# Reading x by channels for the later pairs of tiles: a scaled copy instead of a transpose, and two w_out groups ahead of the next pair

## The chip, the cores and the metric

The kernel runs on all 8 cores of one Trainium2 chip. Each core computes one batch row on its own; nothing is exchanged between cores. The metric is the device time in microseconds (us) of the slowest core. Matmuls run on TensorE (PE in the profile), elementwise work on VectorE (DVE), ScalarE (ACT) and GpSimd (POOL); SyncE (SP) and POOL issue the transfers.

## The reference

What matters of it, for one batch row of 4096 tokens and 1024 channels:

```python
shift, scale, gate = jnp.split(mod, 3, axis=-1)        # mod from c, one row of channels
h = rmsnorm(x, g_norm) * (1.0 + scale[:, None]) + shift[:, None]
z = h @ w_in                                           # pv, pg, q, k, v, gg, a_low, two merge gates
y_pool = mixed * pool_scale * silu(pg)                 # causal pooling of pv, then a grouped product
y_gla = rmsnorm(o, g_gla_head) * silu(gg)              # o: gated linear attention of q, k, v
merged = sigmoid(mg_pool) * (y_pool @ w_pool_out) + sigmoid(mg_gla) * (y_gla @ w_gla_out)
y = rmsnorm(x + gate[:, None] * (merged @ w_out), g_final)
```

The rmsnorm of x divides each token by the root of its own mean square over the channels.

## The kernel before

The 4096 tokens are worked in four pairs of tiles p = 0 to 3, a tile having T = 512 tokens (1024 tokens a pair). For every pair all weight blocks (512 columns of 8 x 128 rows) pass once through five slots in SBUF. The order of all work is one list of steps written out by `all_stages()`; every engine walks this same list and does its own part of each step, waiting on semaphores. A step that writes PSUM has a bank from `plan_banks()`: the bank used longest ago, of four banks in the middle of a pair and of all eight from the first wgo step on until the next pair's gg.

A pair goes like this. `front(p)` has al, up, ln, scan (the decay of the attention) and the 16 v steps; then q and k; `middle(p)` has gg, pv, pg, mgp, wpo and mgg, 96 groups of dense work, with the attention's steps (kt, sc, o, d, st, nrm, ot) put in at fixed places; `back(p)` has 16 wgo steps (L454 to L457) and the first 8 of 16 wo steps (L458 to L466). The last 8 wo steps are the list `rest`, dealt out one a group in the front of the next pair. Most steps with a weight block are 8 matmuls of 128x512.

For wgo, DVE multiplies the bank by a gate into one of three buffers `tmp` (L773) and POOL adds that to `t1` (L874), counted by semaphore mrg. A wo step of tokens s reads all eight channel blocks of `t1` of its tile, so wo 0 waits for the adds of wgo 0 to 7 and wo 8 for those of wgo 8 to 15 (L460). DVE adds the wo bank to a row of x (L785); when a row is whole, ACT squares it (fs), POOL takes the root and DVE scales it (fy, L788), and SP stores it and loads the row that takes its buffer.

x of the next pair is made ready meanwhile. From dense group 54 on, SP loads 128 tokens at a time (L898), ACT squares them with a sum (xs, L513), POOL computes the inverse root (L829, L831), DVE multiplies into bf16 `xn` (xm, L649). Eight xb steps in the back, after every second wgo, each transpose 8 blocks of 128x128 on PE (L393), and DVE writes `hT` from PSUM with times `g1c` plus `shc` (L657), channels on partitions. al and v then read `hT` (L404, L422). The first pair does the same with ACT copying out of PSUM, and is scaled later.

In pair 0 DVE also multiplies w_out by the gate of adaLN, 16 wog steps (L778), of which 8 lie beside wgo 0 to 7.

Of the kernel before, what the change touches and what calls it, by code (L numbers as in the profile page):

```python
# [13 lines left out]
D = 1024  # L14
# [13 lines left out]

PER = dict(xb=8, al=2, up=8, v=16, q=8, k=8, gg=16, pv=16, pg=16, mgp=16, wpo=16, mgg=16, wgo=16, wo=16,
           kt=8, sc=8, ot=8, o=8, d=8, fold=16, ga=2, ada=8)  # L30
# [142 lines left out]
def build_nc():  # L173
# [43 lines left out]
    with ExitStack() as es:  # L217
# [3 lines left out]
        def view(t, b0, shape, dt):  # L221
# [9 lines left out]
            elif len(shape) == 3:  # L231
# [130 lines left out]
        def _(pe):  # L362
# [8 lines left out]
            for key in order:  # L371
# [15 lines left out]
                if st == "xb":  # L387
# [3 lines left out]
                    for kk in range(2):  # L391
                        for s in range(4):
                            m = pe.transpose(out=pT[:, kk, s * 128:(s + 1) * 128], in_=xn[4 * a + s][:, (2 * kp + kk) * 128:(2 * kp + kk + 1) * 128], identity=ident[:, :])  # L393
                    m.then_inc(S["xb_ps"], 1)
                elif st == "ada":
                    pe.wait_ge(ada_in[i], 16)
# [5 lines left out]
                elif st == "al":  # L402
                    if p:
                        pe.wait_ge(S["xb_sb"], 8 * p + 4 * i + 4)  # L404
                    else:
                        pe.wait_ge(S["mod"], 8)
                        pe.wait_ge(S["wal_in"], 16)
# [10 lines left out]
                elif st == "v":  # L418
                    cb, s = divmod(i, 8)
                    sl = slot_ready(pe, p, f"v{cb}")  # L420
                    if p:
                        pe.wait_ge(S["xb_sb"], 8 * p + 4 * (s // 4) + 4)  # L422
                    for k in range(8):
# [80 lines left out]
        def _(act):  # L504
# [3 lines left out]
            for key in order:  # L508
                st, p, i = key
                n = n_of(key)  # L510
                if st == "xs":
                    act.wait_ge(x_in[i], 16 * (p + 1))
                    act.activation(out=xn[i], in_=xt[i % 2] if p else x0[i], func=AF.Square, accum_out=xss[:, i:i + 1]).then_inc(S["x_sq"], 1)  # L513
                elif st == "xb" and p == 0:
                    a, kp = divmod(i, 4)
                    act.wait_ge(S["xb_ps"], n)
                    act.copy(out=hT[a][:, 2 * kp:2 * kp + 2, :], in_=bk(key).bitcast(BF16).rearrange("p (k t) -> p k t", k=2)).then_inc(S["xb_sb"], 1)
                elif st == "al":
                    act.wait_ge(S["al_ps"], n)
                    if p:  # L520
                        act.wait_ge(S["xb_ps"], 8 * p + 8)
                    act.copy(out=alT[i], in_=bk(key)).then_inc(S["al_sb"], 1)
                elif st == "up":
                    a, h = divmod(i, 4)
                    act.wait_ge(S["up_ps"], n)
                    act.wait_ge(S["xb_ps"], 8 * p + 8)
                    act.activation(out=gcum[a][:, h, :], in_=bk(key), func=AF.Exp, scale=-1.0, bias=cols[:, 32 + h:33 + h]).then_inc(S["up_sb"], 1)
# [92 lines left out]
        def _(dve):  # L620
# [22 lines left out]
            for key in order:  # L643
# [3 lines left out]
                if st == "xm":  # L647
                    dve.wait_ge(S["x_rs"], n)
                    dve.tensor_scalar(out=xn[i], in0=xt[i % 2] if p else x0[i], scalar1=xrs[:, i:i + 1], scalar2=None, op0=ALU.mult).then_inc(S["x_xn"], 1)  # L649
                elif st == "xb" and p:  # L650
                    a, kp = divmod(i, 4)
                    dve.wait_ge(S["xb_ps"], n)
                    dve.wait_ge(S["mgg_ps"], 16 * p)
                    pT = bk(key).bitcast(BF16).rearrange("p (k t) -> p k t", k=2)
                    for kk in range(2):
                        k = 2 * kp + kk
                        m = dve.tensor_scalar(out=hT[a][:, k, :], in0=pT[:, kk, :], scalar1=g1c[:, k:k + 1], scalar2=shc[:, k:k + 1], op0=ALU.mult, op1=ALU.add)  # L657
                    m.then_inc(S["xb_sb"], 1)
                elif st == "ada":
# [230 lines left out]
        def _(sp):  # L890
# [6 lines left out]
            def load_x(p, s):  # L897
                sp.dma_start(out=xt[s % 2] if p else x0[s], in_=x_d[p * 1024 + s * 128:p * 1024 + (s + 1) * 128, :]).then_inc(x_in[s], 16)  # L898

            sp.dma_start(out=cols[:, :], in_=cols_d).then_inc(S["cols_in"], 16)  # L900
            for s in range(8):
                load_x(0, s)
            for key in order:
# [11 lines left out]
                elif st == "yp" and i == 15 and p + 1 < NP:  # L915
                    sp.wait_ge(S["yp"], n)
                    sp.wait_ge(S["h_in"], n)
                    sp.wait_ge(S["h_out"], 8 * p + 8)
                    load_x(p + 1, 0)
                    load_x(p + 1, 1)  # L920
# [13 lines left out]
                elif st == "wog" and i % 8 == 7:  # L934
                    cb = i // 8
                    sp.wait_ge(S["wog"], n)
                    sp.dma_start(out=scr[2 + cb], in_=slots[num[(0, f"wo{cb}")] % NSLOT][:, :, :].rearrange("p k n -> p (k n)")).then_inc(wo_out[cb], 16)
                elif st == "xm" and p and i + 2 < 8:
                    sp.wait_ge(S["x_xn"], n)
# [32 lines left out]
def make_in_maps(inputs, cores):  # L972
# [31 lines left out]
```

## Time and profile before

| What | Value |
|---|---|
| Median of 3 runs | 1270.63 us (1270.6 to 1271.07) |
| The profiled execution | 1270.67 us, span of its slowest core 1269.1 us |
| Spans of the 8 cores | 1266.0 to 1269.1 us |
| PE busy | 1223.7 us, 96% of the span |
| DVE, ACT, POOL busy | 607.8, 500.4, 353.9 us |
| Moved by DMA | 148.47 MB, mean 117 GB/s |

A row of a timeline has the start from the beginning of the span, the length, the engine, the source line, the operation, out<-in, the shape, and in brackets how long the engine had sat idle and who released it. Rows of successive like instructions are merged (x16). Ends of matmuls are modelled and overlap the next start, so lengths on PE are best taken from one start to the next.

### The profile page before, as it was taken

What the parts mean: (1) busy time and instruction counts of PE and PEld (TensorE: products, weight loads), DVE (VectorE), ACT (ScalarE), POOL (GpSimd) and SP (SyncE); (2) the same over time, 40 slices, a digit from 0 to 9 for tenths busy, and PEclk for the clock granted to TensorE, in tenths of its full rate; (3) what the DMA queues carried; (4) which work ended last, traced back from release to release, by engine and by line L of the source; (5) the groups of instructions that cost most, each with busy time, mean ns of one, the idle gap of its engine ahead of it and who ended that gap; (6) DMA issues with size and microseconds to landing.
All of it is one profiled execution on the core that took longest, in us unless ns stands there. A gap on an engine that the chain in (4) does not pass through costs nothing.

```text
span 1269.1 us, 22089 instructions; the slowest of 8 cores (1266.0 to 1269.1 us)
## 1 busy us (share of the span) xinstructions
PE 1223.7 (96%) x6576; PEld 599.2 (47%) x6576; DVE 607.8 (48%) x992; ACT 500.4 (39%) x1062; POOL 353.9 (28%) x534
## 2 busy tenths in 40 slices
PE   1899999999999999999999999999999999999997
PEld 1445554454444455454444454545444445555443
DVE  3453565446573146362565226544357324635135
ACT  4162445342154445534035344544215444542402
POOL 6000344214420045221431015421342004521043
PEclk9999999999999999999999999999999999999999
DMA  9996822796379314752178633454237931383103
GB/s 207 169 169 108 185 36 67 152 197 147 78 189 219 84 34 68 147 136 84 34 174 178 179 67 67 76 142 117 67 72 188 217 73 34 68 183 67 67 1 133
DMA packets 29504, 148.47 MB, mean 117 GB/s; under 512 B 4368, under 2 KB 4560, under 8 KB 18384
## 3 DMA queue, kind: packets, MB, share of 16 engines
q0 software_dynamic: 12544, 78.22, 37.3%
q1 hardware_dynamic: 16848, 68.84, 16.1%
q8 instruction: 60, 0.98, 0.3%
q14 instruction: 52, 0.43, 0.1%
HBM read 204.29 MB, written 20.97 MB: 177 GB/s over the span
## 4 chain that ended last, share of the span: by engine, by line
PE 91%; DMA 4%; DVE 1%; POOL 1%; issue 1%; ACT 0%; POOLq 0%; DVEq 0%; ACTq 0%; SPq 0%
PE ps L368 66%; PE ps L465 9%; PE ps L424 8%; DMA yp<-w_ada 3%; PE ps L500 1%; PE ps L487 1%; PE ps L488 1%; PE ps L494 1%; DMA rw<-x 1%; PE ps L393 1%; POOL t L874 1%; PE ps L442 1%; PE ps L417 1%; PE ps L477 1%; PE ps L471 1%
## 5 line engine op out<-in xcount | busy, mean ns | idle before, releaser
L368 PE MATMUL ps<-hT,slot 128*128 128x512 bf16 x2944 | 652.7, 379 | 1.1 <-ACT t L586 0.9
L368 PEld LDWEIGHTS ps<-hT,slot 128*128 128x128 bf16 x2944 | 285.5, 98 | 329.1 <-issue 2.4
L797 POOL DMA_DIRECT2D slot<-w_blocks x70 | 43.1, 616 | 403.8 <-PE ps L368 285.7
L465 PE MATMUL ps<-slot,t 128*128 128x512 bf16 x512 | 119.8, 379 | 3.3 <-POOL t L874 3.3
L368 PE MATMUL ps<-sgg,slot 128*128 128x512 bf16 x512 | 117.7, 379 | 0.0
L368 PE MATMUL ps<-yp,slot 128*128 128x512 bf16 x512 | 113.9, 379 | 0.0
L424 PE MATMUL ps<-slot,hT 128*128 128x512 bf16 x456 | 104.9, 379 | 0.0
L874 POOL TENSOR_TENSOR t<-t,tmp 128x512 bf16<-128x512 bf16 x64 | 76.4, 1195 | 100.7 <-DVE tmp L773 100.7
L617 ACT ACTIVATE junkf<-yo 128x1024 bf16<-128x1024 f32 x27 | 28.4, 1052 | 141.4 <-DVE yo L785 141.4
L685 DVE TENSOR_TENSOR rqk<-ps,rw 128x512 bf16<-128x512 f32 x64 | 44.2, 691 | 82.8 <-PE ps L368 57.7
L752 DVE SCALAR_TENSOR_TENSOR G_f<-G_f,decay,ps 128x256 f32<-128x256 f32 x128 | 53.0, 477 | 61.3 <-PE ps L494 61.2
L465 PEld LDWEIGHTS ps<-slot,t 128*128 128x128 bf16 x512 | 49.7, 98 | 64.9 <-issue 5.7
L773 DVE TENSOR_TENSOR tmp<-ps,yp 128x512 f32<-128x512 f32 x64 | 44.2, 691 | 70.0 <-PE ps L368 63.6
L368 PEld LDWEIGHTS ps<-yp,slot 128*128 128x128 bf16 x512 | 49.8, 98 | 56.8
L862 POOL TENSOR_TENSOR yp<-rw 128x512 bf16<-128x512 f32 x64 | 73.5, 1162 | 11.0 <-ACT rw L577 11.0
L368 PEld LDWEIGHTS ps<-sgg,slot 128*128 128x128 bf16 x512 | 49.2, 98 | 55.5
L743 DVE TENSOR_TENSOR scs<-ps,trimask 128x512 bf16<-128x512 f32 x32 | 22.1, 689 | 111.0 <-PE ps L477 111.0
L424 PEld LDWEIGHTS ps<-slot,hT 128*128 128x128 bf16 x456 | 43.9, 98 | 55.3 <-issue 3.4
L738 DVE TENSOR_TENSOR t<-ps,t 128x512 bf16<-128x512 f32 x64 | 44.2, 690 | 48.0 <-PE ps L368 48.0
L609 ACT ACTIVATE S_bf<-G_f,decay 128x256 bf16<-128x256 f32 x128 | 54.5, 496 | 29.0 <-DVE G_f L752 29.0
L591 ACT ACTIVATE yp<-ps 128x512 bf16<-128x512 f32 x64 | 37.6, 594 | 71.2 <-PE ps L368 71.0
L785 DVE TENSOR_TENSOR yo<-ps,yo 128x512 f32<-128x512 f32 x54 | 37.3, 690 | 51.7 <-PE ps L465 41.1
(123 smaller groups left out, 1321.7 us busy)
## 6 DMA issues: line engine op xcount, KB each, us to landing
slot<-w_blocks POOLq DMA_DIRECT2D x70, 1024.0 KB, 11.7
rw<-x SPq DMA_DIRECT2D x29, 512.0 KB, 7.9
yo<-x SPq DMA_DIRECT2D x27, 512.0 KB, 6.9
y<-yo SPq DMA_DIRECT2D x27, 512.0 KB, 5.6
slot<-wscr SPq DMA_DIRECT2D x12, 1024.0 KB, 5.2
y<-rw SPq DMA_DIRECT2D x5, 512.0 KB, 2.7
rv<-x SPq DMA_DIRECT2D x4, 512.0 KB, 7.9
rqk<-x SPq DMA_DIRECT2D x4, 512.0 KB, 12.7
```

The lines of the kernel that those rows point to most:

```text
L368: m = pe.matmul(bk(key), lhsT=slot[:, k, j * 128:(j + 1) * 128], rhs=rhs3[:, k, :], start=(k == 0), stop=(k == 7))
L424: m = pe.matmul(bk(key), lhsT=hT[s // 4][:, k, (s % 4) * 128:(s % 4 + 1) * 128], rhs=sl[:, k, :], start=(k == 0), stop=(k == 7))
L465: m = pe.matmul(bk(key), lhsT=t1[s // 4][:, k, (s % 4) * 128:(s % 4 + 1) * 128], rhs=sl[:, k, :], start=(k == 0), stop=(k == 7))
L591: act.activation(out=ypool[a][:, j, :], in_=bk(key), func=AF.Sigmoid).then_inc(S["mgg_sb"], 1)
L609: m = act.activation(out=S_bf[:, h, :], in_=G_f[:, h, :], func=AF.Copy, scale=decay[:, p % 2, h, i:i + 1])
L685: dve.tensor_tensor(out=(qd if st == "q" else kinv)[:, i, :], in0=bk(key), in1=edge[m % 4], op=ALU.mult).then_inc(S[st + "_sb"], 1)
L738: dve.tensor_tensor(out=t1[a][:, j, :], in0=bk(key), in1=t1[a][:, j, :], op=ALU.mult).then_inc(S["wpo_sb"], 1)
L752: m = dve.scalar_tensor_tensor(out=G_f[:, h, :], in0=G_f[:, h, :], scalar=decay[:, pp % 2, h, pi:pi + 1], in1=pD[:, h * 256:(h + 1) * 256] ...
L773: dve.tensor_tensor(out=tmp[q % 3][:, :], in0=bk(key), in1=ypool[a][:, j, :], op=ALU.mult).then_inc(S["wgo_sb"], 1)
L797: pool.dma_start(out=slots[num[(p, b)] % NSLOT][:, :, :].rearrange("p k n -> p (k n)"), in_=wb_d[WROW[b]]).then_inc(slot_in["cast", num[(p ...
L862: pool.tensor_tensor(out=ypool[a][:, j, :], in0=pl[i % 3], in1=spg[i % 4], op=ALU.mult).then_inc(S["yp"], 1)
L874: pool.tensor_tensor(out=t1[a][:, j, :], in0=t1[a][:, j, :], in1=tmp[tmp_no[key] % 3][:, :], op=ALU.add).then_inc(S["mrg"], 1)
```

## The change

For pairs 1 to 3, x is also given transposed (`x_t`, laid out by the host), and `hT` is no longer made by transposes. The token loads, squares and roots stay. The factors per token are spread over all partitions: DVE writes two diagonal matrices of the eight inverse roots of a tile, in bf16 a high and a low part (xd), PE multiplies a matrix of ones by both (rb, two matmuls a tile), and ACT copies the result to `xrb`. In the back, SP loads 128 channels by 1024 tokens at a time, DVE multiplies them by `g1c` and by `xrb` (xc, two instructions), and ACT adds `shc` in place (two more). In pair 0 the eight xc steps stand after wgo 6 and after the first seven pairs of wgo and wo; in pairs 1 and 2 after every second wgo and every second pair of them. al and v of the next pair wait for all eight. Two wo groups now stand ahead of the first al.

```diff
 def middle(p):
-            at.setdefault(56 + 5 * s, []).append(("xm", p + 1, s))
+            at.setdefault(56 + 5 * s, []).append(("xd", p + 1, s))
+        for a in range(2):
+            at.setdefault(73 + 20 * a, []).append(("rb", p + 1, a))
...
 def back(p):
-        if p + 1 < NP and j % 2:
-            out.append(("xb", p + 1, j // 2))
+        if p + 1 < NP and (j == 6 if p == 0 else j % 2 == 0):
+            out.append(("xc", p + 1, 0 if p == 0 else j // 2))
...
-        if p + 1 < NP and i % 2:
-            out.append(("xb", p + 1, 4 + i // 2))
+        if p + 1 < NP and p == 0 and i < 7:
+            out.append(("xc", p + 1, 1 + i))
+        elif p + 1 < NP and i % 2 == 0:
+            out.append(("xc", p + 1, 4 + i // 2))
...
 def all_stages():
-            if n and rest:
+            if n == 0 and rest:
+                out += rest.pop(0) + rest.pop(0)
+            elif rest:
                 out += rest.pop(0)
...
+        xrb = [view(r_w, 8192 + 2048 * a, (T,), F32) for a in range(2)]
+        xch = [view(r_qk, 4096 * i, (2 * T,), F32) for i in range(4)]
...
         # TensorE
+                elif st == "rb":
+                    pe.wait_ge(S["x_lo"], 8 * (p - 1) + 4 * i + 4)
+                    pe.matmul(bk(key), lhsT=ones[:, :], rhs=dhi.rearrange("p a b -> p (a b)"), start=True, stop=False)
+                    pe.matmul(bk(key), lhsT=ones[:, :], rhs=dlo.rearrange("p a b -> p (a b)"), start=False, stop=True).then_inc(S["rb_ps"], 1)
...
         # al and v, p > 0
-                        pe.wait_ge(S["xb_sb"], 8 * p + 4 * i + 4)
+                        pe.wait_ge(S["xb_sb"], 8 * p + 8)
...
         # ScalarE
+                elif st == "xc":
+                    act.wait_ge(S["x_raw"], n - 8)
+                    for a in range(2):
+                        m = act.activation(out=hT[a][:, i, :], in_=hT[a][:, i, :], func=AF.Identity, bias=shc[:, i:i + 1])
+                    m.then_inc(S["xb_sb"], 1)
...
         # VectorE
+                elif st == "xd":
+                    dve.wait_ge(S["x_rs"], n)
+                    if i == 4 or (i == 0 and p > 1):
+                        dve.wait_ge(S["rb_ps"], 2 * (p - 1) + i // 4)
+                    dve.tensor_scalar(out=dhi[:, i % 4, :], in0=ident[:, :], scalar1=xrs[:, i:i + 1], scalar2=None, op0=ALU.mult).then_inc(S["x_hi"], 1)
+                    dve.wait_ge(S["x_hi"], n - 8)
+                    dve.scalar_tensor_tensor(out=dlo[:, i % 4, :], in0=ident[:, :], scalar=xrs[:, i:i + 1], in1=dhi[:, i % 4, :], op0=ALU.mult, op1=ALU.subtract).then_inc(S["x_lo"], 1)
+                elif st == "xc":
+                    dve.wait_ge(xc_in[i % 4], 16 * (2 * (p - 1) + i // 4 + 1))
+                    dve.wait_ge(S["rb_sb"], 2 * p)
                     dve.wait_ge(S["mgg_ps"], 16 * p)
+                    for a in range(2):
+                        m = dve.scalar_tensor_tensor(out=hT[a][:, i, :], in0=xch[i % 4][:, a * T:(a + 1) * T], scalar=g1c[:, i:i + 1], in1=xrb[a], op0=ALU.mult, op1=ALU.mult)
+                    m.then_inc(S["x_raw"], 1)
...
         # SyncE
+                elif st == "xc" and i + 4 < 8:
+                    sp.wait_ge(S["x_raw"], n - 8)
+                    load_channels(p, i + 4)
+                elif st == "o" and i == 7 and p + 1 < NP:
+                    sp.wait_ge(S["o_ps"], n)
+                    for k in range(4):
+                        load_channels(p + 1, k)
```

## Rows read from the trace of the kernel before

**Rows 1.** The page: the chain that ended last, share of the span by engine.
```profile
PE 91%; DMA 4%; DVE 1%; POOL 1%; issue 1%; ACT 0%; POOLq 0%; DVEq 0%; ACTq 0%; SPq 0%
```

**Rows 2.** Waits of PE: us in total, times, longest.
```profile
PE ps L465 <- POOL t L874: 3.3, 5, 0.9
```

**Rows 3.** Timeline of PE in the back of pair 1.
```profile
601.06 3.62 PE L368 MATMUL ps<-sgg,slot 128*128 128x512 bf16 x16
604.51 0.61 PE L393 MATMUL ps<-ident,rw 128*128 128x128 bf16 x8
604.96 3.62 PE L368 MATMUL ps<-sgg,slot 128*128 128x512 bf16 x16
...
616.66 1.89 PE L368 MATMUL ps<-sgg,slot 128*128 128x512 bf16 x8
618.92 1.89 PE L465 MATMUL ps<-slot,t 128*128 128x512 bf16 x8 [0.38 <-POOL t L874]
```

**Rows 4.** Timeline of PE: back of pair 0, first wo.
```profile
314.06 1.89 PE L368 MATMUL ps<-sgg,slot 128*128 128x512 bf16 x8
316.88 1.89 PE L465 MATMUL ps<-slot,t 128*128 128x512 bf16 x8 [0.93 <-POOL t L874]
```

**Rows 5.** Timeline of PE: back of pair 3, where no xb stands.
```profile
1203.13 15.70 PE L368 MATMUL ps<-sgg,slot 128*128 128x512 bf16 x72
1219.65 1.89 PE L465 MATMUL ps<-slot,t 128*128 128x512 bf16 x8 [0.82 <-POOL t L874]
...
1243.83 1.89 PE L465 MATMUL ps<-slot,t 128*128 128x512 bf16 x8
1246.54 13.97 PE L465 MATMUL ps<-slot,t 128*128 128x512 bf16 x64 [0.82 <-POOL t L874]
```

**Rows 6.** Timeline of DVE, back of pair 1: from wgo's bank to hT.
```profile
604.92 0.69 DVE L773 TENSOR_TENSOR tmp<-ps,yp 128x512 f32<-128x512 f32 x1 [1.03 <-PE ps L368]
605.53 0.99 DVE L657 TENSOR_SCALAR hT<-ps,g1c,shc 128x512 bf16<-128x512 bf16 x2
```

**Rows 7.** Timeline of POOL, back of pair 1: adds of wgo 1 and wgo 7.
```profile
605.82 1.16 POOL L874 TENSOR_TENSOR t<-t,tmp 128x512 bf16<-128x512 bf16 x1 [0.56 <-DVE tmp L773]
...
617.51 1.16 POOL L874 TENSOR_TENSOR t<-t,tmp 128x512 bf16<-128x512 bf16 x1 [0.56 <-DVE tmp L773]
```

**Rows 8.** Lines L725, L572 by source: ns min/median/max of DVE's and ACT's nearest operations.
```profile
L725 DVE SCALAR_TENSOR_TENSOR rw<-rw x50: 691/693/694, 144.8 to 1113.9; 128x512 f32<-128x512 f32 x50
...
L572 ACT COPY rw<-ps x64: 562/586/590, 142.6 to 1108.2; 128x512 f32<-128x512 f32 x64
```

**Rows 9.** Timelines of DVE, then POOL: an add of POOL issued during a wog.
```profile
301.13 0.68 DVE L778 TENSOR_TENSOR slot<-slot,gate_bc 128x512 bf16<-128x512 bf16 x1
...
301.43 1.40 POOL L874 TENSOR_TENSOR t<-t,tmp 128x512 bf16<-128x512 bf16 x1 [1.67 <-DVE tmp L773]
```

**Rows 10.** Timelines of POOL, then DVE: a subtraction of DVE issued during a product of POOL.
```profile
452.74 1.15 POOL L862 TENSOR_TENSOR yp<-rw 128x512 bf16<-128x512 f32 x1 [1.51 <-ACT rw L577]
...
453.06 1.37 DVE L712 TENSOR_TENSOR rw<-rw 128x512 f32<-128x512 f32 x1
```

**Rows 11.** Timelines of POOL, then DVE: root issued under two operations of DVE in a row.
```profile
669.36 0.55 POOL L881 TENSOR_TENSOR rsy<-rsy,mhalf 128x1 f32<-128x1 f32 x1
...
681.28 1.42 POOL L881 TENSOR_TENSOR rsy<-rsy,mhalf 128x1 f32<-128x1 f32 x1
...
681.00 1.29 DVE L788 SCALAR_TENSOR_TENSOR yo<-yo,rsy,gfin_bc 128x1024 f32<-128x1024 f32 x1 [0.81 <-POOL rsy L881]
682.20 1.22 DVE L673 TENSOR_TENSOR_SCAN rw<-cmask,rw 128x512 f32<-128x512 bf16 x1
```

**Rows 12.** Stretch of pair 1's back: busy us of PE, PEld, DVE, ACT, POOL; clock, DMA.
```profile
608.00:647.00 39.00, 38.62 (x227) 19.02 (x225) 20.86 (x34) 3.45 (x6) 19.27 (x20) 1.00 0.28 64
```

**Rows 13.** Timeline of DVE, front of pair 2: wo 10's row of x.
```profile
660.64 0.69 DVE L785 TENSOR_TENSOR yo<-ps,yo 128x512 f32<-128x512 f32 x1 [2.85 <-DMA yo<-x]
```

More of the change, by code:

```diff
@@ L27 @@
 COPIES = ("pv0", "pv1", "wo0", "wo1")
-PER = dict(xb=8, al=2, up=8, v=16, q=8, k=8, gg=16, pv=16, pg=16, mgp=16, wpo=16, mgg=16, wgo=16, wo=16,
+PER = dict(xb=8, rb=2, al=2, up=8, v=16, q=8, k=8, gg=16, pv=16, pg=16, mgp=16, wpo=16, mgg=16, wgo=16, wo=16,
            kt=8, sc=8, ot=8, o=8, d=8, fold=16, ga=2, ada=8)
@@ L180, in build_nc @@
     x_d = din("x", [NTOK, D])
+    xt_d = din("x_t", [NP, 8, 128, 2 * T])
     cols_d = din("cols", [128, 36])
@@ L236, in build_nc @@
         ident = sb("ident", [128, 128], BF16)
+        ones = sb("ones", [128, 128], BF16)
         trimask = sb("trimask", [128, 128], BF16)
@@ L297, in build_nc @@
         rows = [yo[m % NYO][:, :] if m < 8 * NP - 5 else view(r_w, 4096 * (m - 8 * NP + 5), (D,), F32) for m in range(8 * NP)]
+        xrb = [view(r_w, 8192 + 2048 * a, (T,), F32) for a in range(2)]
+        dhi = view(r_w, 12288, (4, 128), BF16)
+        dlo = view(r_w, 13312, (4, 128), BF16)
+        xch = [view(r_qk, 4096 * i, (2 * T,), F32) for i in range(4)]
+        xjunk = view(r_w, 14336, (D,), BF16)
         ps_bc, bg_bc = yo[0], yo[2]
@@ L318, in build_nc @@
         x_in = [es.enter_context(nc.semaphore(f"x_in{j}")) for j in range(8)]
+        xc_in = [es.enter_context(nc.semaphore(f"xc_in{j}")) for j in range(4)]
         r_in = [es.enter_context(nc.semaphore(f"r_in{j}")) for j in range(NYO + 5)]
@@ L348, in taken @@
                     eng.wait_ge(S["g_up"], n_of(old))
+                elif old[0] == "rb":
+                    eng.wait_ge(S["rb_sb"], n_of(old) - 2)
                 elif old[0] != "v":
@@ L421, in _ @@
                     if p:
-                        pe.wait_ge(S["xb_sb"], 8 * p + 4 * (s // 4) + 4)
+                        pe.wait_ge(S["xb_sb"], 8 * p + 8)
                     for k in range(8):
@@ L512, in _ @@
                     act.wait_ge(x_in[i], 16 * (p + 1))
-                    act.activation(out=xn[i], in_=xt[i % 2] if p else x0[i], func=AF.Square, accum_out=xss[:, i:i + 1]).then_inc(S["x_sq"], 1)
+                    if p and i:
+                        act.wait_ge(S["x_sq"], n - 1)
+                    act.activation(out=xjunk if p else xn[i], in_=xt[i % 2] if p else x0[i], func=AF.Square, accum_out=xss[:, i:i + 1]).then_inc(S["x_sq"], 1)
                 elif st == "xb" and p == 0:
@@ L517, in _ @@
                     act.copy(out=hT[a][:, 2 * kp:2 * kp + 2, :], in_=bk(key).bitcast(BF16).rearrange("p (k t) -> p k t", k=2)).then_inc(S["xb_sb"], 1)
+                elif st == "xc":
[3 more added lines that the diff above has]
+                    m.then_inc(S["xb_sb"], 1)
+                elif st == "rb":
+                    act.wait_ge(S["rb_ps"], n - 2)
+                    act.copy(out=xrb[i], in_=bk(key)).then_inc(S["rb_sb"], 1)
                 elif st == "al":
@@ L520, in _ @@
                     if p:
-                        act.wait_ge(S["xb_ps"], 8 * p + 8)
+                        act.wait_ge(S["xb_sb"], 8 * p + 8)
                     act.copy(out=alT[i], in_=bk(key)).then_inc(S["al_sb"], 1)
@@ L648, in _ @@
                     dve.wait_ge(S["x_rs"], n)
[L649 to L652, printed above, removed]
-                    dve.wait_ge(S["mgg_ps"], 16 * p)
[L654 to L658, printed above, removed]
+                    dve.tensor_scalar(out=xn[i], in0=x0[i], scalar1=xrs[:, i:i + 1], scalar2=None, op0=ALU.mult).then_inc(S["x_xn"], 1)
+                elif st == "xd":
[8 more added lines that the diff above has]
+                    dve.wait_ge(S["rb_sb"], 2 * p)
+                    dve.wait_ge(S["mgg_ps"], 16 * p)
+                    for a in range(2):
+                        m = dve.scalar_tensor_tensor(out=hT[a][:, i, :], in0=xch[i % 4][:, a * T:(a + 1) * T], scalar=g1c[:, i:i + 1], in1=xrb[a], op0=ALU.mult, op1=ALU.mult)
+                    m.then_inc(S["x_raw"], 1)
                 elif st == "ada":
@@ L794, in _ @@
             pool.memset(to, 1.0).then_inc(S["pool_set"], 1)
+            pool.memset(ones[:, :], 1.0)
             def cast(p, b):
@@ L898, in load_x, with load_channels @@
                 sp.dma_start(out=xt[s % 2] if p else x0[s], in_=x_d[p * 1024 + s * 128:p * 1024 + (s + 1) * 128, :]).then_inc(x_in[s], 16)
+            def load_channels(p, k):
+                sp.dma_start(out=xch[k % 4], in_=xt_d[p, k]).then_inc(xc_in[k % 4], 16)
             sp.dma_start(out=cols[:, :], in_=cols_d).then_inc(S["cols_in"], 16)
@@ L918, in _ @@
                     sp.wait_ge(S["h_out"], 8 * p + 8)
+                    sp.wait_ge(S["l_out"], 6 * p + 6)
                     load_x(p + 1, 0)
@@ L937, in _ @@
                     sp.dma_start(out=scr[2 + cb], in_=slots[num[(0, f"wo{cb}")] % NSLOT][:, :, :].rearrange("p k n -> p (k n)")).then_inc(wo_out[cb], 16)
-                elif st == "xm" and p and i + 2 < 8:
-                    sp.wait_ge(S["x_xn"], n)
+                elif st == "xd" and i + 2 < 8:
+                    sp.wait_ge(S["x_sq"], n)
                     load_x(p, i + 2)
+                elif st == "xc" and i + 4 < 8:
[5 more added lines that the diff above has]
+                        load_channels(p + 1, k)
                 elif st == "fy":
@@ L992, in make_in_maps @@
         m["x"] = f(inputs["x"][b])
+        m["x_t"] = f(m["x"].reshape(NP, 2 * T, 8, 128).transpose(0, 2, 3, 1))
         m["cols"] = f(np.concatenate([col(f(inputs["c"][b]))] + rest, axis=1))
```

4 lines of the change are left out of this document (2 added, 2 removed).

## The prediction

> **What bounds the kernel now.** First the page: the chain that ended last is 91% PE [rows 1], so what ends on PE's path counts and the rest counts only where it makes PE wait. Then PE's waits: the step that waits for POOL is wo, 3.3 us in all [rows 2]. Then the timeline of PE in a back. A group of 8 matmuls of 128x512 takes 1.73 us (two in 3.45) and one xb step 0.45 us (604.51 to 604.96) [rows 3]. The gaps in front of wo 0 are best taken from start to start: 618.92 less 616.66 less 1.73 is 0.53 us in pair 1, and 1.09 in pair 0 [rows 3, 4]. In pair 3, whose back has no xb, it is 0.99 (nine groups of 1.73 from 1203.13), and a second gap of 0.98 stands ahead of wo 8, where wo 8 follows straight on wo 7 [rows 5]. This back already has the shape that the change gives to the other three.
>
> **Why those gaps stand.** wo 0 needs the add of wgo 7, and only wgo 8 lies between. From rows: wgo 1 has been issued by 604.51 and DVE reads its bank at 604.92, so 0.41 after the issue; POOL's add starts 0.90 after DVE's (605.82); it takes 1.16; and wo 0 starts 0.25 after the end of the last (617.51 plus 1.16 to 618.92) [rows 3, 6, 7]. Together 2.72 us against 1.73 of cover: 0.99. An xb step in between was 0.45 more cover.
>
> **What is removed.** 24 xb steps of 0.45 us: -10.7 us on PE. In the middle DVE's xm goes for two small operations, and PE's rb comes two groups after the last factor is due; the nearest DVE operations are ready with several us in hand at that point, so I take no wait.
>
> **What is added on PE.** Six rb steps of two matmuls at 1.73 / 8 = 0.216 us: +2.6 us. Also 64 rows of ones from POOL at the start, beside waits: nothing, at most 0.2.
>
> **What is added beside PE.** ACT gets 16 additions a boundary, nearest row 0.59 us each [rows 8]: 9.4 us in a stretch where ACT is busy 3.45 of 39 us [rows 12]: hidden, unless xc 7 ends less than some 1.5 us before al; it stands four PE groups (6.9 us) ahead. ACT's squares of finished rows queue behind them, by a few tenths. The 4 MB of channels a boundary fall where the DMA engines are busy 0.28 of the time [rows 12]; four loads are started at the end of o 7, some 18 us before the first is used. Hidden; if they were late, DVE would hold wgo's banks.
>
> DVE's xc is two operations with both tensors in SBUF, 0.69 us each [rows 8], 0.61 from issue to issue as in a row of others (604.92 to 605.53) [rows 6]; the old pair took about 0.9. That looks like +0.3 us, but it isn't the cost. The old one read PSUM. POOL's add at 605.82, under the old pair that began at 605.53, has its 1.16 us [rows 6, 7]. Beside an operation of DVE with two SBUF tensors they don't: an add issued at 301.43, under a wog that ends at 301.81, ends at 302.83, 1.02 after the wog [rows 9]. The other way round, a subtraction issued at 453.06 under a product of POOL that ends at 453.89 ends at 454.43, 0.54 after it, with 1.37 us for 0.69 [rows 10]. So the two take turns. Who goes next when DVE has two in a row? A root of POOL, 0.55 us alone, is issued at 681.28 under an operation of DVE that ends at 682.29, while DVE's next is issued at 682.20; the root ends at 682.70, in the middle of that next one [rows 11]. POOL gets in between. For an add, which reads all along, I take it that DVE's second then waits for the add's end; this is the one step that no row shows in full.
>
> By the Trainium skill (SBUF, State Buffer, section Who interferes with whom) the one of the two that issues first holds a shared pair of ports for its whole instruction and the other fully blocks. Read literally, a blocked add would need all of its 1.16 us after the release where the row has 1.02, and a blocked DVE operation 0.69 where it has 0.54; the sum below would be some 3 us higher, about 1278.5. I go by the rows.
>
> **wo 0 in pairs 1 and 2.** xc stands after wgo 0, 2, 4, 6. Times from the issue end of wgo 0: drain 0.40; xc a issued 1.01, ends 1.70; add 0 was issued at 1.31, so it ends at 2.72; xc b at 3.26; drain of wgo 1 starts 3.19 instead of 2.13. From then on one round for two groups is: drain to add 0.91, add 1.16, xc a 0.54, add 1.02, xc b 0.54, less 0.08 by which the next is issued early: 4.1 us, where PE makes two groups in 3.46. Drains of wgo 3, 5, 7 start at 7.3, 11.4, 15.5. The add of wgo 7 ends at 15.5 + 0.91 + 1.16 = 17.6, wo 0 starts at 17.8, and PE was ready at 8 x 1.73 = 13.8. Gap 4.0 instead of 0.53: +3.5 each, +7.0. Eight banks cover the lag, so PE waits nowhere earlier.
>
> **wo 0 in pair 0.** Only xc 0 lies there, between wgo 6 with its wog and wgo 7. From the issue end of wgo 6: drain 0.40, wog to 1.7, add 6 to 2.7, xc a to 3.25, xc b to 3.9, drain of wgo 7 from 3.8, next wog to 5.1, add 7 to 6.1, wo 0 at 6.4 against 3.5: gap 2.9 instead of 1.09, +1.8.
>
> **wo 8.** It is moved ahead of al, v and the last xb: only wo 7 covers the add of wgo 15. That is the second gap of rows 5, 0.98, plus xc 7 ahead of wgo 15's drain. In pairs 1 and 2 the drain slips by under 0.1: 1.05 each. In pair 0 xc 6 and 7, with a scaling of a row between, leave DVE about 0.95 late: 1.9. Before there was none: +4.0. Moving two wo groups brings row stores and the weight loads behind wo 14 and 15 two groups earlier in SP's and POOL's queues; nothing waits for those.
>
> **Sum.** -10.7 + 2.6 + 7.0 + 1.8 + 4.0 = +4.7 us. On the profiled execution (span 1269.1, time 1270.67, 1.6 outside it) that is 1275.3 us; the median of the runs shown is 0.04 lower, nothing beside this.
>
> **Rivals.** (a) DVE's two operations in a row keep the port and POOL waits for both. Then xc is 1.3 us in one piece, a round fits in 3.46, wo 0's gap is 1.3 in pairs 1 and 2 (+1.5) and 2.3 in pair 0 (+1.2), wo 8 is +3.6: -10.7 + 2.6 + 6.3 = -1.8, 1268.9 us. For it: the pair is issued back to back; against: the root of rows 11. (b) The multiplication of two float32 tensors doesn't hold POOL back at all. The gaps are those of rows 5 with DVE's plain queue: wo 0 1.1 (pairs 1, 2) and 1.7 (pair 0), wo 8 1.05 and 1.2, together +5.0: -3.1, 1267.6 us, faster. Against it are rows 9 and 10. (c) A transfer becomes the wait on top of the forecast. Before, DVE already stood 2.85 us for the row of x that wo 10 adds to [rows 13], and with it all drains behind. wo 10 now comes about 3 us earlier and its load doesn't, so DVE stands about 6 us; the bank is wanted again eight steps on (al, v, wo, up, v, wo, up, v), some 7.9 us after wo 10. By this PE just isn't held; a load 1 us later gives +1 us a boundary, 1278.3. The point between the forecast and (a) is a round of 3.46 us: above it DVE and POOL fall behind at every second wgo, below it they catch up. (b) is the rival on the other side of no change.
>
> **How the numbers follow.** Forecast 0.60, (a) 0.16, (b) 0.13, (c) 0.08, others 0.03. The range reaches from (b) to (c): 1267.6 to 1279.0. What can be told from no change here is about 0.2%, 2.5 us. Faster by more: most of (b), 0.12. Slower by more: the forecast without its low tail, and (c), 0.67. Within: (a) and that tail, 0.21.
>
> **What would show it.** In the changed profile: adds of wgo in backs 1 and 2 alternating with xc, one of each xc pair about 1.6 us long instead of 0.69; wgo's drains falling behind by 0.65 us a round; PE's waits for POOL at wo growing from 3.3 us to about 15, in eight places, the largest near 4. If xc pairs are 1.3 us and adds 2.0, (a) holds; if neither is stretched, (b). If PE waits for an rb, for al behind ACT, or DVE for a channel load, one of the steps costed at nothing is wrong. The sum is wrong by most if the take-over between two operations of DVE doesn't go to a long add.

## The result, and the profile after

The changed kernel takes 1281.92 us (median) where the kernel before takes 1270.85 in the same comparison: the ratio is 1.0087, with a 95% interval of 1.0072 to 1.0102. It is slower by 11 us. The forecast was 1275.3 with a range up to 1279.0. The profiled execution took 1281.92 us; its slowest core is core 4 with a span of 1280.4, and the eight spans are 1276.4 to 1280.4. All times and ratios here and below are medians of undisturbed runs alone, as in some executions the cores of one die run at a lower clock and take longer.

The page of the changed kernel, its busy times and its chain (before: [rows 1]):

```profile
PE 1217.0 (95%) x6279; PEld 591.0 (46%) x6396; DVE 624.3 (49%) x1016; ACT 534.7 (42%) x1116; POOL 351.1 (27%) x535
...
PE 90%; DMA 3%; issue 3%; DVE 2%; POOL 1%; ACT 0%; DVEq 0%; POOLq 0%; SPq 0%; ACTq 0%
```

PE is busy 6.7 us less than the 1223.7 of before, and the span is 11.3 longer. So PE stands, and its waits say for whom (us in total, times, longest; before: [rows 2]):

```profile
PE ps L486 <- POOL t L911: 16.2, 8, 3.8
```

The timeline of PE in the backs of pairs 0, 1 and 2 (before: [rows 3, 4]):

```profile
298.45 15.70 PE L385 MATMUL ps<-sgg,slot 128*128 128x512 bf16 x71
317.04 0.94 PE L486 MATMUL ps<-slot,t 128*128 128x512 bf16 x2 [2.89 <-POOL t L911]
...
320.34 2.00 PE L385 MATMUL ps<-sgg,slot 128*128 128x512 bf16 x8
...
346.85 5.30 PE L486 MATMUL ps<-slot,t 128*128 128x512 bf16 x16 [2.06 <-POOL t L911]
352.08 0.61 PE L431 MATMUL ps<-hT,wal 128*32 128x512 bf16 x8
...
605.25 15.70 PE L385 MATMUL ps<-sgg,slot 128*128 128x512 bf16 x71
624.76 1.01 PE L486 MATMUL ps<-slot,t 128*128 128x512 bf16 x2 [3.82 <-POOL t L911]
...
627.95 1.24 PE L385 MATMUL ps<-sgg,slot 128*128 128x512 bf16 x5
...
650.40 1.89 PE L486 MATMUL ps<-slot,t 128*128 128x512 bf16 x8
653.33 3.61 PE L486 MATMUL ps<-slot,t 128*128 128x512 bf16 x16 [1.04 <-POOL t L911]
656.87 0.61 PE L431 MATMUL ps<-hT,wal 128*32 128x512 bf16 x8
...
909.67 15.70 PE L385 MATMUL ps<-sgg,slot 128*128 128x512 bf16 x71
929.18 1.01 PE L486 MATMUL ps<-slot,t 128*128 128x512 bf16 x2 [3.81 <-POOL t L911]
...
932.55 3.09 PE L385 MATMUL ps<-sgg,slot 128*128 128x512 bf16 x8
935.47 0.81 PE L486 MATMUL ps<-slot,t 128*128 128x512 bf16 x3
```

Two things are to be seen. The first is the gaps. Nine groups of 1.73 us from 605.25 end at 620.82, and wo 0 starts at 624.76: 3.9 us, the same in pair 2, and 3.0 in pair 0. Ahead of wo 8 it is 653.33 less 650.40 less 1.73, that is 1.20, in pair 1; worked out alike it is 2.22 in pair 0 and 1.12 in pair 2. Together 15.4 us.

The second is what stands behind the gaps. From the start of wo 0 to the start of the next group there are 3.19 us in pair 1 (624.76 to 627.95), 3.30 in pair 0 and 3.37 in pair 2, where a group of eight takes 1.73; in pair 2 the next one takes another 2.92. Behind the gap of wo 8 in pair 0 two groups take 5.23 (346.85 to 352.08) instead of 3.46. The table by stretches gives the granted clock (the number after the engines' busy times; then DMA share and GB/s) behind three of these gaps, with ordinary stretches beside them:

```profile
318.00:321.00 3.00, 2.79 (x8) 1.11 (x8) 0.28 (x1) 0.00 (x0) 0.00 (x0) 0.57 0.79 329
...
605.00:621.00 16.00, 15.89 (x73) 7.04 (x72) 13.62 (x15) 4.60 (x7) 9.24 (x8) 1.00 0.65 156
625.00:628.00 3.00, 2.78 (x8) 1.06 (x8) 0.00 (x0) 0.00 (x0) 0.63 (x1) 0.54 0.15 60
628.00:650.00 22.00, 21.89 (x102) 9.94 (x103) 14.08 (x21) 6.08 (x10) 9.46 (x11) 1.00 0.35 75
...
929.00:934.00 5.00, 4.59 (x11) 1.76 (x13) 1.07 (x2) 0.00 (x0) 1.04 (x1) 0.50 0.18 69
```

1.00 is 2.4 GHz and 0.50 is 1.2 GHz: where PE has stood for 3 to 4 us, it starts again at or near half its clock. Behind the 2.22 us ahead of wo 8 in pair 0 the granted clock is 0.72 from 347 to 349 and 0.62 from 349 to 352, and behind the gaps of 1.20 and 1.12 us the groups have their 1.73 us. Against 1.73 us a group, the loss over the six gaps is 1.57, 1.46, 1.64 and 1.19 us behind wo 0 and 1.77 behind wo 8 of pair 0: 7.6 us on core 4.

Now DVE and POOL in the same back, which make the gaps:

```profile
610.22 1.30 DVE L809 TENSOR_TENSOR tmp<-ps,yp 128x512 f32<-128x512 f32 x2
611.44 1.37 DVE L693 SCALAR_TENSOR_TENSOR hT<-rqk,g1c,rw 128x512 bf16<-128x512 f32 x1
612.73 1.65 DVE L693 SCALAR_TENSOR_TENSOR hT<-rqk,g1c,rw 128x512 bf16<-128x512 f32 x1
614.31 1.28 DVE L809 TENSOR_TENSOR tmp<-ps,yp 128x512 f32<-128x512 f32 x2
...
628.90 1.40 DVE L693 SCALAR_TENSOR_TENSOR hT<-rqk,g1c,rw 128x512 bf16<-128x512 f32 x2
```

```profile
611.10 1.16 POOL L911 TENSOR_TENSOR t<-t,tmp 128x512 bf16<-128x512 bf16 x1 [1.36 <-DVE tmp L809]
612.22 1.62 POOL L911 TENSOR_TENSOR t<-t,tmp 128x512 bf16<-128x512 bf16 x1
615.19 2.73 POOL L911 TENSOR_TENSOR t<-t,tmp 128x512 bf16<-128x512 bf16 x2 [1.35 <-DVE tmp L809]
```

A pair of xc takes 2.94 us beside the adds (611.44 to 614.38), and 1.40 us in the same trace where no add of POOL falls into it (628.90). The ends show the turns: the first add ends at 612.26 and the first xc 0.55 us later (612.81), the second add 1.03 us after that (613.84), the second xc 0.54 us after that (614.38). A round of two groups is 614.31 less 610.22: 4.09 us, where PE makes them in 3.46.

### The profile page after: what moved, and what is told of

It reads as the page before. It is cut to its first block, busy times and chain, and to the rows that moved or that the text cites. A ratio compares the mean times of both kernels' runs of the same rounds, so it can differ in the third digit from the quotient of the medians.

```text
span 1280.4 us, 21801 instructions; the slowest of 8 cores (1276.4 to 1280.4 us)
## 1 busy us (share of the span) xinstructions
PE 1217.0 (95%) x6279; PEld 591.0 (46%) x6396; DVE 624.3 (49%) x1016; ACT 534.7 (42%) x1116; POOL 351.1 (27%) x535
## 4 chain that ended last, share of the span: by engine, by line
PE 90%; DMA 3%; issue 3%; DVE 2%; POOL 1%; ACT 0%; DVEq 0%; POOLq 0%; SPq 0%; ACTq 0%
PE ps L385 66%; PE ps L486 8%; PE ps L445 8%; DMA yp<-w_ada 3%; DVE hT L693 1%; PE ps L521 1%; PE ps L508 1%; PE ps L515 1%; PE ps L509 1%; DVE tmp L809 1%; POOL t L911 1%; PE ps L498 1%; PE ps L492 1%; PE ps L463 1%; PE ps L438 0%
## 5 line engine op out<-in xcount | busy, mean ns | idle before, releaser
L385 PE MATMUL ps<-hT,slot 128*128 128x512 bf16 x2877 | 642.0, 379 | 4.0 <-ACT t L617 0.2
L486 PE MATMUL ps<-slot,t 128*128 128x512 bf16 x497 | 124.0, 393 | 17.5 <-POOL t L911 16.2
L911 POOL TENSOR_TENSOR t<-t,tmp 128x512 bf16<-128x512 bf16 x64 | 79.1, 1242 | 103.1 <-DVE tmp L809 102.6
L899 POOL TENSOR_TENSOR yp<-rw 128x512 bf16<-128x512 f32 x64 | 73.4, 1162 | 11.1 <-ACT rw L608 10.3
L544 ACT ACTIVATE hT<-hT,shc 128x512 bf16<-128x512 bf16 x48 | 32.0, 714 | 102.2 <-DVE hT L693 102.2
```

Source lines behind the costliest of these rows:

```text
L385: m = pe.matmul(bk(key), lhsT=slot[:, k, j * 128:(j + 1) * 128], rhs=rhs3[:, k, :], start=(k == 0), stop=(k == 7))
L486: m = pe.matmul(bk(key), lhsT=t1[s // 4][:, k, (s % 4) * 128:(s % 4 + 1) * 128], rhs=sl[:, k, :], start=(k == 0), stop=(k == 7))
L899: pool.tensor_tensor(out=ypool[a][:, j, :], in0=pl[i % 3], in1=spg[i % 4], op=ALU.mult).then_inc(S["yp"], 1)
L911: pool.tensor_tensor(out=t1[a][:, j, :], in0=t1[a][:, j, :], in1=tmp[tmp_no[key] % 3][:, :], op=ALU.add).then_inc(S["mrg"], 1)
```

## The experiments

Three batches of four kernels, each measured beside the kernel before, whose median moved between 1270.65 and 1271.02 us from batch to batch. Where no base is named, a kernel is built on the changed one.

**e1_fill: the gaps filled with idle matmuls.**

```diff
 elif st == "wo":
+    if p + 1 < NP and i in (0, 8):
+        for _r in range(12 if i == 0 else 4):
+            pe.matmul(bk(key), lhsT=ones[:, :], rhs=cmask[:, :], start=True, stop=True)
     pe.wait_ge(S["mrg"], 16 * p + 8 * (s // 4) + 8)
```

> The changed kernel with idle matmuls (ones by cmask, never read) on PE ahead of the wait for the adds: 12 before wo 0 (2.6 us) and 4 before wo 8 (0.9 us) at each of the three boundaries. They add 10.4 us of work to PE, all of it inside gaps of 3.0, 4.0, 4.0 and 2.2, 1.2, 1.1 us. Theory (the clock of TensorE falls to half after the gaps and costs 7.6 us of the changed kernel's time): the granted clock stays at 1.00 through the backs and the time falls to about 1274.5 us. Rival (PE is slow after the gaps for another reason, weights or transfers): the slow groups stay, 1282 us or more.

Measured: 1275.4 us, ratio 1.0039 (1.0024 to 1.0054). PE in the back of pair 1:

```profile
616.80 2.75 PE L483 MATMUL ps<-cmask,ones 128*128 128x512 bf16 x12
620.78 1.89 PE L489 MATMUL ps<-slot,t 128*128 128x512 bf16 x8 [1.23 <-POOL t L914]
622.51 1.89 PE L385 MATMUL ps<-sgg,slot 128*128 128x512 bf16 x8
```

PE does 48 matmuls more, 10.4 us of work without use, and the kernel is 6.5 us faster. wo 0 starts as late after wgo 8 as before (620.78 less 616.80), but takes 1.73 us and not 3.19. The adds come no earlier; only the clock has changed. The 6.5 us stand against the 7.6 counted on core 4.

**e2_root_in_psum: the roots are read from PSUM.** xc then has one tensor in SBUF and not two.

```diff
-    dve.scalar_tensor_tensor(..., scalar=g1c[:, i:i + 1], in1=xrb[a], ...)
+    dve.scalar_tensor_tensor(..., scalar=g1c[:, i:i + 1], in1=bk(("rb", p, a)), ...)
```

rb moves behind wgo 0, ScalarE's copy goes, and two banks stay with the roots until xc 7.

> The changed kernel, but the roots spread over the partitions stay in PSUM and xc reads them there, so that each of its operations has one tensor in SBUF and one in PSUM; rb moves behind wgo 0, and six banks are left to the rest. Theory (xc and POOL's adds take turns at a port as both of xc's tensors are in SBUF): xc pairs are 1.3 us, adds 1.16; the gap before wo 0 falls from 4.0 to about 1.1 us in pairs 1 and 2 and from 3.0 to about 2 in pair 0, wo 8's to 1.1 to 1.4; with the clock's 7.6 us or most of it gone too, 1266 to 1269 us. Rival (DVE is behind by its own work or waits for channels): gaps stay near 4, 1282 us. If the gaps go but the clock falls all the same: about 1274.

Measured: 1278.49 us, ratio 1.0065 (1.0049 to 1.0081). DVE and POOL no longer take turns, but most of the lost time is still there, and the expected 1266 to 1269 us were missed. The waits of PE, and its timeline near wgo 15 of pair 1:

```profile
PE ps L490 <- POOL t L912: 8.4, 8, 2.0
PE ps L389 <- DVE hT L694: 7.9, 3, 2.8
```

```profile
642.13 1.89 PE L490 MATMUL ps<-slot,t 128*128 128x512 bf16 x8
646.56 1.89 PE L389 MATMUL ps<-sgg,slot 128*128 128x512 bf16 x8 [2.54 <-DVE hT L694]
```

The waits for POOL fell from 16.2 to 8.4 us, and a wait on hT stands in their place. The bank used longest ago is the one just given back by the roots, and wgo 15 takes it while xc 7 still reads it. That is a fault of this experiment and says nothing on the change, so the next run takes it out:

**e5_psum_fixed: the same, but a bank of the roots counts as just used when xc 7 is done.**

```diff
 if key[0] == "xc" and key[2] == 7:
+    for b in pinned:
+        used[b] = t
     pinned.clear()
```

> As e2_root_in_psum (the roots stay in two PSUM banks, so that DVE's xc reads PSUM), but a bank that held a root counts as just used when xc 7 is done, so that the last wgo steps don't take the bank that xc 7 still reads. If e2's missing gain was its own new wait (PE on hT, 7.9 us in 3 places, with the clock falling behind it): that wait is gone, gaps of wo 0 stay near 2.1, 1.2, 1.2 us, wo 8's near 1.1, and the time is 1266 to 1269 us, at or below the kernel before. If something else of the new way of reading x costs the time (the channel loads, ACT's additions), it stays near 1278.

Measured: ratio 0.9989 (0.9979 to 1.0), 1269.56 us, half a microsecond outside what was expected. DVE and then POOL in the back of pair 1:

```profile
612.59 1.40 DVE L696 SCALAR_TENSOR_TENSOR hT<-rqk,g1c,ps 128x512 bf16<-128x512 f32 x2
...
612.88 1.17 POOL L914 TENSOR_TENSOR t<-t,tmp 128x512 bf16<-128x512 bf16 x1 [0.21 <-DVE tmp L812]
```

The pair of xc takes 1.40 us in place of 2.94, and an add issued in its middle (612.88) has its 1.17. The gaps of wo 0 are 2.1, 1.2 and 1.2 us by starts, those of wo 8 1.5, 1.2 and 1.1: 7.1 us less than in the changed kernel. The time is 12.4 less; with the shorter gaps go the slow groups behind them: the changed kernel had 7.6 us of them, and here one stands alone, behind the 2.1 us of pair 0. So the second operand in SBUF is what costs the change most of what it lost. The Trainium skill (SBUF, State Buffer, section Who interferes with whom) states that an instruction of VectorE with two SBUF inputs contends with a GpSimd instruction that reads SBUF, and that one with at most one does not; both traces agree, with 2.94 and 1.40 us.

**e3_placed: xc 0 after wgo 1, the others beside wo 0 to 4.**

```diff
-if p + 1 < NP and (j == 6 if p == 0 else j % 2 == 0):
-    out.append(("xc", p + 1, 0 if p == 0 else j // 2))
+if p + 1 < NP and j == 1:
+    out.append(("xc", p + 1, 0))
 ...
+out += [("xc", p + 1, k) for k in {0: (1, 2), 1: (3, 4), 2: (5,), 3: (6,), 4: (7,)}.get(i, ())]
```

> The changed kernel with xc at other places only: xc 0 after wgo 1, 1 and 2 after wgo 8, 3 and 4, 5, 6, 7 after the next four, in all three boundaries. Beside wo, POOL has one add in 3.46 us instead of two. Theory: turns cost nothing there; the gap before wo 0 is about 1.0 us in pairs 1 and 2 and 1.3 in pair 0, before wo 8 about 1.0, none long enough for the clock: about 1266 us. Rival (cost is in xc itself wherever it stands): gaps move to wo 8, 1275 or more.

Measured: 1268.0 us, ratio 0.9979 (0.9969 to 0.9989): 13.9 us faster than the changed kernel and a little faster than the one before, with xc's operands as they were but xc in another place, where POOL has one add in two groups. Most of the gaps are 1.0 to 1.2 us; that of wo 0 in pair 0 is 2.98 on the slowest core, and the clock fell behind it (wo 0 takes 3.06 us). That one, expected at 1.3, and the groups behind it are why it is 2 us over what was expected.

**e4_before_wout_first and e6_al_first: two w_out groups ahead of al, done and undone.** The first is the kernel before with this part alone, the second the changed kernel without it.

```diff
-if n and rest:
+if n == 0 and rest:
+    out += rest.pop(0) + rest.pop(0)
+elif rest:
     out += rest.pop(0)
```

> The kernel before with one part of the change alone: two wo groups ahead of the next pair's first al. Theory: wo 8 has only xb 7 and wo 7 between it and the add of wgo 15, 2.17 us of cover for 2.72, so a new gap of 0.55 us at three boundaries: +1.6 us, 1272.4. Rival (it costs nothing, the add is long done): 1270.8.

> The changed kernel with the two w_out groups back behind al, one part of the change undone. Theory (wo 8 ahead of al is a loss: its gaps of 2.2, 1.2 and 1.1 us and pair 0's 1.8 us at the lower clock): PE's waits at wo 8 vanish, al and v don't wait for xc 7 by more than a few tenths, 1277 to 1279 us. Rival (al would wait for DVE's late xc and ACT's addition, which the two groups cover): waits of al for hT of over 1.5 us a boundary, 1282 us or more.

Measured: e4 1272.34 us, ratio 1.0013 (1.0003 to 1.0024), 1.7 us slower than the kernel before, as expected. e6 has the ratio 1.0066 (1.0041 to 1.0090), its time is 1279.3 us from only two runs (1278.8 and 1279.84), and PE's waits for POOL are 12.2 us in 5 places instead of 16.2 in 8. al and v now wait for the last hT, 1.9 us in 3 places, of which 1.23 stand in pair 0. Putting w_out first costs in both kernels: 1.7 us alone, about 2.6 with the rest of the change. The intervals of e6 and of the changed kernel overlap, so the second figure is less sure than the first.

**e8_before_shift: the kernel before, each wo step one wgo later.** So two groups cover the add of wgo 7, and not one.

```diff
-    out += [("wgo", p, 8 + i)] + first[i]
+    out += [("wgo", p, 8 + i)] + (first[i - 1] if i else [])
 ...
+out += first[7]
```

> The kernel before with only the wo steps one wgo later. What the new way of reading x is worth must be read against this kernel, not against the one before. Theory: its gaps of 1.09, 0.53, 0.53, 0.98 and 0.98 us vanish, 1266.5 us; e7_placed_shift is then faster by about the 8.1 us that PE saves (24 transposes of 0.45 less six rb of 0.43). Rival: the xb transposes already cover these, and the time stays within 1 us of the kernel before.

Measured: 1266.7 us, ratio 0.9965 (0.9952 to 0.9978). No gap above 0.5 us is left in any back. An order of two steps was worth 4.3 us in the kernel before (1271.02 in this batch), whose five gaps are 4.1 us.

**e7_placed_shift: both ideas in the changed kernel, xc further behind.** wo as in e8; xc 0 and 1 beside wo 0, the last beside wo 4.

```diff
+    out += [("xc", p + 1, k) for k in {1: (0, 1), 2: (2,), 3: (3, 4), 4: (5, 6), 5: (7,)}.get(i, ())]
```

> The changed kernel with only the order of steps in the back changed: each wo step stands one wgo later, so that two groups lie between wgo 7 and wo 0 and three between wgo 15 and wo 8, and xc stands in the first half only after the second wgo and later, where these groups cover it. Theory (what was lost is the gaps of wo 0 and wo 8 and the lower clock behind them, and nothing else of the change costs): no gap over 0.3 us and no stretch at half the clock in any back. From 1282 less 15.5 us of gaps less 7.6 us of slow groups: near 1259 us. Rival (the additions or the channel loads cost something that the gaps hide): 1264 or more, with a wait for DMA or ACT in its place.

Measured: 1282.21 us, ratio 1.0085 (1.0066 to 1.0103). The theory, that nothing but the gaps costs anything, missed by 23 us. Waits and timelines of PE, DVE and SP:

```profile
PE ps L483 <- POOL t L908: 19.5, 3, 6.9
```

```profile
653.75 5.80 PE L483 MATMUL ps<-slot,t 128*128 128x512 bf16 x16 [6.88 <-POOL t L908]
```

```profile
646.98 1.42 DVE L690 SCALAR_TENSOR_TENSOR hT<-rqk,g1c,rw 128x512 bf16<-128x512 f32 x2 [5.66 <-DMA rqk<-x_t]
```

```profile
626.68 8.00 SPq L935 DMA_DIRECT2D rqk<-x_t  x4
```

The wait is put down to POOL, but DVE is behind it, and a load behind DVE. There are four buffers for eight channel blocks, so block k + 4 is asked for when xc k is done. With all xc close together the four reloads are asked for in 8 us, up to 634.7, and DVE has the last at 646.98, 12.3 us later. DVE stands 5.7 us, with the drains of wgo and so wo 8 behind it. In the changed kernel the first reload is asked for 16 us earlier and none is waited for. These rows are of the slowest core; the eight spans are 1273.1 to 1281.8, and on the least one DVE waits 2.6 us for the same load.

**e9_psum_shift and e10_placed_shift2: the two ways without late loads.** e9 is e5_psum_fixed with wo as in e8. e10 is e3_placed with wo as in e8; against e7 it differs by the places of xc alone.

> e5_psum_fixed (roots in PSUM, xc where the change puts it, channels loaded at an even pace) with each wo step one wgo later. Theory (the change costs nothing but the gaps of wo 0 and wo 8, and e7_placed_shift lost because its crowded xc made the loads of channels late): no gap over 0.5 us in any back, no wait of DVE for a channel load, about 1259 us: the 1266.9 of e8_before_shift less the 8.1 us that PE saves. Rival (something else of the change costs): 1263 or more.

> The changed kernel with e3_placed's order of xc (xc 0 after wgo 1, the others beside wo 0 to 4) and each wo step one wgo later. Against e7_placed_shift only the places of xc differ, and with them when channels are asked for: the first reload starts some 16 us earlier. If late loads were e7's loss: its waits of 6 to 7 us at wo 8 shrink to under 2 us, pair 0's gap at wo 0 falls from e3's 2.2 us to about 0.5, and the time is 1259 to 1262 us. If e7's loss was anything else of the later wo, it stays above 1270.

Measured: e9 1259.35 us, ratio 0.9912 (0.9897 to 0.9927), with gaps of 0.6 to 0.7 us left at wo 8, where none over 0.5 was expected; e10 1257.54, ratio 0.9900 (0.9883 to 0.9916), 1.5 us under the expected range. SP and PE of e10:

```profile
605.55 17.21 SPq L937 DMA_DIRECT2D rqk<-x_t  x4
```

```profile
634.96 1.89 PE L384 MATMUL ps<-sgg,slot 128*128 128x512 bf16 x8
636.69 7.07 PE L485 MATMUL ps<-slot,t 128*128 128x512 bf16 x32
643.69 0.61 PE L430 MATMUL ps<-hT,wal 128*32 128x512 bf16 x8
```

Counted from wo 0 of the same back, the four reloads start 14.6 us earlier than in e7 (10.4 us before wo 0 and not 4.2 after it), and they spread over 17 us; no xc waits for one, and wo 6 to 9 run through without a gap. Both versions beat both kernels, e10 by 13.1 us the one before and by 24.4 the changed one. Against e8, which has the better order without the change, it is 9.2 us faster by the medians and 8.3 by the two ratios; PE's own saving, 10.7 less 2.6 or 8.1 us, fits within the intervals.

**e11_gap_short and e12_gap_long: the price of a gap alone.** The base is e8, which has none. ScalarE makes three or six idle copies after wgo 9, and wo 0 of pairs 0 to 2 waits for them.

```diff
 # ScalarE
+elif st == "wgo" and i == 9 and p + 1 < NP:
+    act.wait_ge(S["wgo_ps"], n)
+    for r in range(3):                  # 6 in e12
+        act.copy(out=junkf[:, 0:512], in_=cmask[:, :]).then_inc(S["idle"], 1)
 # TensorE, wo
+if i == 0 and p + 1 < NP:
+    pe.wait_ge(S["idle"], 3 * p + 3)
```

> The price of a gap by itself: e8_before_shift, whose backs have no gap, with wo 0 of pairs 0 to 2 made to wait for three idle copies of ScalarE (128x512) started when wgo 9 is done; nothing is left out. Expected gaps of about 2.5 us (0.4 to the first, three of 0.6 to 0.7, 0.1 to PE), 7.5 us in all. If a gap costs its own length: 1266.9 + 7.5 = 1274.4 us. If the clock falls behind it, 1.5 us more each where it falls: up to 1279.

> As e11_gap_short with six copies: gaps of about 4.6 us, 13.8 us in all. If a gap costs its own length: 1280.7 us. Theory (behind each gap of this size the clock is at its lower level for the next group or two, 1.5 to 1.8 us each): 1285 to 1286 us, with two groups at 0.43 us a matmul behind each gap.

Measured: e11 1277.46 us, e12 1286.78. By starts, all three gaps are 2.64 us in e11 and 4.76 in e12, on all cores. PE of e11 at the gaps of pairs 1 and 2, then PE of e12 at that of pair 1:

```profile
625.92 3.51 PE L468 MATMUL ps<-slot,t 128*128 128x512 bf16 x8 [2.48 <-ACT junkf L621]
629.27 0.61 PE L394 MATMUL ps<-ident,rw 128*128 128x128 bf16 x8
...
930.68 1.89 PE L468 MATMUL ps<-slot,t 128*128 128x512 bf16 x8 [2.48 <-ACT junkf L621]
932.40 0.61 PE L394 MATMUL ps<-ident,rw 128*128 128x128 bf16 x8
```

```profile
630.69 3.57 PE L468 MATMUL ps<-slot,t 128*128 128x512 bf16 x8 [4.60 <-ACT junkf L621]
634.06 1.06 PE L394 MATMUL ps<-ident,rw 128*128 128x128 bf16 x8
634.91 2.05 PE L369 MATMUL ps<-sgg,slot 128*128 128x512 bf16 x8
```

The same gap of 2.64 us has a group of 3.35 us behind it in pair 1 (625.92 to 629.27) and one of 1.72 in pair 2. Over the eight cores of this execution no slow group stands behind the three gaps on core 0 (span 1270.3 us), one on cores 1, 6 and 7 (1272.5 to 1273.1) and two on cores 2 to 5 (1272.9 to 1275.9). Behind 4.76 us a slow group stands each time, on all eight cores. Three short gaps cost 10.8 us against e8 and are 7.9 long; three long ones cost 20.1 and are 14.3 long. So on the slowest core a gap costs its own length and on average about another 1 us at 2.64 and 2 us at 4.76; by the intervals of the ratios either is known to some 0.8 us only, and the rows of the single cores are the firmer evidence.

## Why the prediction missed

Its direction was right and its size was not: +11.1 us for +4.7. Step by step:

| Step | Forecast | Measured |
|---|---|---|
| xc pair: add gets in between, round of two groups | 4.1 us | 4.09 us |
| gap of wo 0, pairs 1 and 2 | 4.0 each | 3.9 each |
| gap of wo 0, pair 0 | 2.9 | 3.0 |
| gap of wo 8, pairs 0, 1, 2 | 1.9, 1.05, 1.05 | 2.22, 1.20, 1.12 |
| wait for the row of x behind wo 10 | 6 us, PE not held | 6.32 us in pair 1, PE not held |
| ScalarE's additions, channel loads | nothing | no wait of PE or DVE for them, though an addition takes 0.71 us and not 0.59 |
| clock behind the gaps | no term | +7.6 us |

**The step that failed is the sum itself: stalls were counted as gaps only.** Its terms +7.0, +1.8 and +4.0 are lengths in which PE stands, and none says what PE does next. Four groups behind the gaps of wo 0 took 2.9 to 3.4 us instead of 1.73, and wo 8 and 9 of pair 0 together 5.23 instead of 3.46. With the term the sum is -10.7 + 2.6 + 13.3 + 7.6 = 12.8 us, where 13.3 is 15.4 less the 2.15 of before. The two spans differ by 11.3. Of the 1.5 left, some 0.7 is a wait of PE for ScalarE that was 0.9 us in the kernel before and is 0.2 in this one; the other 0.8 stands before the first back: al of pair 0 starts at 57.24 us in the kernel before and at 56.38 in this one, most of it a shorter wait for a load of w_ada (1.0 and 0.3 us). Why these two waits are shorter was not tested; the spans are from different cores (6 and 4). That the clock is the cause and not a companion is shown from two sides: filling the gaps gave 6.5 us back (e1), and making gaps where there had been none cost more than their length (e11, e12).

The kernel before couldn't show this in its backs: its longest gap there was 1.09 us [rows 4], and no slow group stands behind it. But its trace has slow matmuls at the start, where PE had stood for 17.8 and 10.5 us with little work in between:

```profile
39.22 3.15 PE L379 MATMUL ps<-slot,hT 128*128 128x512 bf16 x7 [0.31 <-DVE hT L668]
...
47.08 1.67 PE L379 MATMUL ps<-slot,hT 128*128 128x512 bf16 x7
```

The first seven take 2.94 us from start to start (39.22 to 42.16) and the later seven 1.51 (47.08 to 48.59). The granted clock is listed as 1.00 for that stretch, so there only the starts give it away, and no run tests the cause there. A forecast that opens gaps of 3 and 4 us ought to have looked for such rows and taken at least one slow group a gap, 3.45 less 1.73, as the upper end.

**The turns themselves were forecast rightly.** The row that no trace of before showed in full came out as assumed: 0.55, 1.03 and 0.54 us for the forecast's 0.54, 1.02 and 0.54. The dearer reading beside it, by which a blocked operation needs its whole time after the release (1278.5 us), is not borne out by these. The top of the range, 1279.0, is 0.7 above what (c) gives by its own sum; the result lies beyond both.

**Point (a) of the rivals, that DVE keeps the port for two in a row, fell** with the pair's 2.94 us. **(b), no contest at all, fell** in the same row, and e5 shows what it would have given with the clock in it: 1269.6, where the prediction said 1267.6. **(c), a late row of x, fell** too: DVE did stand 6.32 us and PE did not wait. A late load was in the end what sank e7, but of the channels and with a gap of 7 us; the change as it is has room there.

**Costs taken at nothing.** The two edits that the forecast took at nothing, additions and loads, are at nothing only in this order of steps, as e7 shows for the loads: with xc crowded, 4 buffers don't cover a transfer of 12 us.

## What to carry to other kernels

Price a stall of TensorE in two terms, the gap and the work behind it: here a gap of 2.6 us cost about 3.6 on average and one of 4.8 us 6.7, and gaps of about 1 us cost only themselves. When an elementwise step moves to operands in SBUF, look whether the other elementwise engine feeds TensorE at that moment; moving the step (e3) or leaving one operand in PSUM (e5) each took the whole loss back, and giving the consumer one group more of cover on top of either another 10 us. That cover alone, with xc where the change puts it, was not run. And compare a change with the best order of steps that each side can have: in the order it was given in, this one lost 11 us, and in the better one it won 8 to 9.

## What the runs showed of the hardware that was not expected

- TensorE at 1.2 GHz behind a gap: 0.54 granted over 3 us behind a gap of 3.9, and 0.50 over 5 us behind another. The Trainium skill (TensorE: Matmul & The Clock Gate, Part 1: The HAM clock gate) states two levels of this clock, 1.2 and 2.4 GHz, the lower one being that of an engine that has been idle; these rows agree.
- Whether the clock falls isn't settled by the length of the gap alone: the same 2.64 us had a slow group behind them in pair 1 and not in pair 2 of one core, and over the eight cores none to two of the three gaps had one. So one kernel's cores lose different amounts, and the slowest core sets the time.
- Useless matmuls can make a kernel faster: 10.4 us of them gained 6.5 us.
- Between two operations of VectorE issued back to back, each with two SBUF tensors, a waiting add of GpSimd gets in. The forecast had taken this from a neighbouring row, and the pair's 2.94 us instead of 1.40 show it.
